# Moving work within the first unit, around the last sums and in the last tile of a hybrid decoder layer

## The chip, the cores and the metric

One Trainium2 chip, all 8 of its cores. Each core runs the same program on one batch element and no data passes between cores. The metric is the device time of the slowest core, in microseconds (us); the kernel before takes 966.92 us, the median of 3 runs (966.31 to 967.08).

## The reference

x is (8, 4096, 1024) float32. Per batch element:

```python
xn = rms_norm(x, ln_g)                       # over 1024
b_gate, c_gate, x_conv, g_conv, x_lru, g_lru = split(xn @ w_in)      # 6 x 1024 columns
y_conv = b_gate * causal_conv3(c_gate * x_conv)
y_conv = headwise_rms_norm(y_conv, 8 heads) * silu(g_conv)
u = causal_conv4(x_lru) + lru_conv_b
r, i = sigmoid(blockdiag(u, w_a) + b_a), sigmoid(blockdiag(u, w_i) + b_i)
a = exp(8 r log_sigmoid(lam)); drive = sqrt(1 - a*a) * (i * u)
h[t] = a[t] h[t-1] + drive[t]
y_lru = headwise_rms_norm(h, 16 heads) * silu(g_lru)
out = rms_norm(x + concat(y_conv, y_lru) @ w_out, final_g)
```

## The kernel before

A core works through 4 stretches of 1024 positions, and in each through 8 blocks of 128 channels: 32 units u = 0 to 31 (NU). In a unit TensorE makes six projections of one channel block, named X (x_lru), XC (x_conv), GL, GC (the two SiLU gates), CC (c_gate) and BB (b_gate), each in two halves of 512 positions, 8 matmuls of 128x512 a half. `proj(h, u, q)` (L455 on, the matmul at L465) makes the q-th of the 12 halves in the order of ORDER0 (unit 0), ORDER1 (units 1 to 8) or ORDER, in PSUM bank q % 4; it waits until the half that used the bank four earlier has been read. The gate maps R and I (`gate`, L512 and L515) need lUH, the bf16 copy of the convolved u; the head norm sums are `norm_conv` (NC, L524, L529) and `norm_lru` (NL, L540, L544). They and the output tiles take banks 4 to 7 in turn, in the order of the list `aux`.

The output projection runs 9 units behind: in unit u TensorE makes tile g = u - 9 of 128 rows in two halves (`out_half`, 16 matmuls of 128x512 each at L575). The first, out_half(0, 0) in unit 9, waits for all eight pieces of W_out:

```python
if g == 0 and i == 0:
    for q in range(8):
        h.wait_ge(d_wo[q], 16)
```

After the last unit, tiles 24 to 31 follow one another. Tiles 24 and 25 are split into an early part (14 of the 16 channel blocks) and a late part of the two blocks that the last unit makes (`final_c` L1032, `final_l` L1040).

Every engine has its own program, an order written out by hand, and runs it strictly in that order; only semaphore waits bind the engines. There is no planner. SP issues plain loads, stores and the transposes of rows into xnT (`transpose_x`, L279), one row tile per unit. GpSimd issues the loads that change f32 into bf16: `cast_w(h, u + 2)` (L352), the 1536 KB of weights of unit u + 2, which begins when the last BB matmul of unit u is done (`h.wait_ge(e_proj["BB"], 2 * (u - 2) + 2)`, with u + 2 for its u), and behind it in the same unit `load_wout(h, u)` (L357), piece u of W_out. GpSimd also takes the roots (`pow_in` L362, `pow_out` L367) that turn a mean square into a scale.

At the start, x tiles 0 to 7 and the weights of X, XC, GL, GC and CC are loaded as f32 by SP. ScalarE squares each x tile (`square_row`, L691) and takes its root by Ln and Exp (`rstd_in`, L697, L700); VectorE makes the scaled rows (`mk_xn`, L1092), TensorE transposes them through PSUM (`transposes`, L551), VectorE or ScalarE (`copy_xT`, tiles 4 and 5, L704) copies them to xnT (`put_xT`, L1097), VectorE casts the five weights (`cast_first`, L1147). X of unit 0 is made in quarters of 128 positions (`proj_first`, L478). Then ScalarE copies and taps X (L712, L724), VectorE adds three more taps (L967) and casts lUH (L975). At the end `end_act` and `end_dve` finish the last tile with its own root on ScalarE.

## Time and profile before

| | |
|---|---|
| profiled execution | 966.73 us |
| its slowest core's span (core 5) | 965.6 us |
| spans of the eight cores | 963.1 to 965.6 us |
| TensorE busy | 945.4 us, 98% |
| VectorE busy | 790.8 us, 82% |
| ScalarE busy | 821.2 us, 85% |
| GpSimd busy | 151.9 us, 16% |
| DMA read and written | 166 GB/s over the span |

The page describes one execution on its slowest core. PE is TensorE's matmuls, PEld its weight loads, DVE is VectorE, ACT ScalarE, POOL GpSimd, SP the queue that issues DMAs. An engine's busy share says how near it is to setting the time; its waits say who held it up. The rows below are from core 5 where none is named.

### The profile page before, as it was taken

How to read it: one execution, taken by the hardware profiler on the slowest of the kernel's cores; microseconds unless marked ns; L12 is line 12 of the kernel's file. 1: busy time of each engine (PE TensorE's matmuls, PEld its weight loads, DVE VectorE, ACT ScalarE, POOL GpSimd, SP SyncE). 2: the span in 40 equal slices, each digit the busy share in tenths (PEclk: the TensorE clock that was granted, in tenths of full speed). 3: DMA queues.
4: the chain of work that ended last, by engine and by line, in shares of the span. 5: the costliest groups of instructions: out<-in, count | busy, mean ns of one | idle time of the engine just before them, and what ended most of it. 6: DMA issues, size and time to landing. Idle time of an engine off the chain costs nothing.

```text
span 965.6 us, 16923 instructions; the slowest of 8 cores (963.1 to 965.6 us)
## 1 busy us (share of the span) xinstructions
PE 945.4 (98%) x4656; PEld 420.3 (44%) x4656; DVE 790.8 (82%) x849; ACT 821.2 (85%) x1173; POOL 151.9 (16%) x274
## 2 busy tenths in 40 slices
PE   5999999999999999999999999999999999999997
PEld 3544444444444444444444444444444444444443
DVE  4799999998888888888888898888787787788544
ACT  5799999999988988988988988988888988888522
POOL 1222222221111112221112211111000001100000
PEclk9999999999999999999999999999999999999999
DMA  8888877787545566455566555655334555330342
GB/s 256 166 153 151 135 131 134 132 150 143 100 111 118 106 135 138 106 110 119 105 134 140 107 109 119 104 113 120 71 79 81 99 110 109 76 79 18 96 171 109
DMA packets 47467, 114.51 MB, mean 119 GB/s; under 512 B 28177, under 2 KB 28305, under 8 KB 43538
## 3 DMA queue, kind: packets, MB, share of 16 engines
q0 software_dynamic: 6624, 53.48, 34.8%
q1 hardware_dynamic: 40322, 59.59, 22.0%
q8 instruction: 42, 0.69, 0.3%
q14 instruction: 47, 0.39, 0.1%
q10 hardware_dynamic: 432, 0.37, 0.1%
HBM read 143.83 MB, written 16.78 MB: 166 GB/s over the span
## 4 chain that ended last, share of the span: by engine, by line
PE 94%; ACT 2%; DMA 1%; DVE 1%; issue 1%; SPq 0%; POOL 0%; ACTq 0%; DVEq 0%; POOLq 0%
PE ps L465 67%; PE ps L575 22%; PE ps L512 1%; DMA Y<-x 1%; PE ps L524 1%; PE ps L515 1%; PE ps L540 1%; ACT cS L691 0%; PE ps L544 0%; SPq L267 0%; PE ps L529 0%; DVE l L1059 0%; POOL sti L362 0%; ACT xnT L704 0%; PE ps L478 0%
## 5 line engine op out<-in xcount | busy, mean ns | idle before, releaser
L465 PE MATMUL ps<-xnT,wbuf 128*128 128x512 bf16 x3056 | 682.6, 380 | 0.8 <-ACT l L724 0.5
L465 PEld LDWEIGHTS ps<-xnT,wbuf 128*128 128x128 bf16 x3056 | 295.3, 98 | 370.0 <-issue 22.6
L575 PE MATMUL ps<-wout,Y 128*128 128x512 bf16 x1024 | 230.5, 381 | 0.3 <-ACT cA L813 0.3
L575 PEld LDWEIGHTS ps<-wout,Y 128*128 128x128 bf16 x1024 | 100.5, 98 | 122.4 <-issue 2.9
L967 DVE SCALAR_TENSOR_TENSOR l<-l,PAR,l 128x1024 f32<-128x1024 f32 x96 | 123.2, 1283 | 11.9 <-ACT l L724 3.0
L1002 DVE SCALAR_TENSOR_TENSOR cB<-cA,PAR,cB 128x1024 f32<-128x1024 f32 x64 | 82.1, 1283 | 6.6 <-POOL cA L389 3.4
L367 POOL TENSOR_TENSOR sto<-sto,mhalf 128x1 f32<-128x1 f32 x31 | 30.5, 984 | 356.1 <-DVE sto L1077 356.1
L1105 DVE TENSOR_TENSOR xr<-ps,xr 128x512 f32<-128x512 f32 x56 | 38.3, 687 | 52.7 <-PE ps L575 52.7
L1059 DVE TENSOR_TENSOR_SCAN l<-l,HS 128x1024 f32<-128x1024 f32 x32 | 75.2, 2351 | 7.5 <-DVE l L1051 7.5
L746 ACT ACTIVATE cSG<-ps 128x512 f32<-128x512 f32 x64 | 37.8, 591 | 34.1 <-PE ps L465 33.8
L1045 DVE SCALAR_TENSOR_TENSOR l<-l,l 128x1024 f32<-128x1024 f32 x32 | 39.2, 1224 | 31.1 <-ACT l L761 31.1
L813 ACT ACTIVATE cA<-ps,epsb 128x512 f32<-128x512 f32 x64 | 40.5, 687 | 16.3 <-PE ps L524 16.3
L753 ACT ACTIVATE l<-ps,PAR 128x512 f32<-128x512 f32 x64 | 44.6, 698 | 8.9 <-PE ps L512 6.9
L691 ACT ACTIVATE cS<-xin 128x1024 bf16<-128x1024 f32 x28 | 30.4, 1084 | 24.0 <-DVE xin L1105 24.0
L691 ACT ACTIVATE cS<-xr 128x1024 bf16<-128x1024 f32 x27 | 28.5, 1057 | 25.9 <-DVE xr L1105 25.9
L362 POOL TENSOR_TENSOR sti<-sti,mhalf 128x1 f32<-128x1 f32 x24 | 28.7, 1198 | 118.9 <-DVE sti L1071 118.9
L400 POOL COPY HS<-l 128x1 f32<-128x1 f32 x32 | 19.7, 615 | 174.1 <-DVE l L1059 174.1
L724 ACT ACTIVATE l<-ps,PAR 128x512 f32<-128x512 f32 x64 | 46.5, 783 | 0.0
L1051 DVE TENSOR_TENSOR l<-l 128x1024 f32<-128x1024 f32 x32 | 39.2, 1226 | 8.2 <-ACT l L773 7.5
L1008 DVE TENSOR_TENSOR cB<-ps,cB 128x512 f32<-128x512 f32 x64 | 41.2, 686 | 3.2
L740 ACT ACT_TABLE_LOAD x32 | 41.1, 1283 | 1.9 <-PE ps L465 1.4
L988 DVE TENSOR_TENSOR cA<-ps,cB 128x512 f32<-128x512 f32 x64 | 41.8, 684 | 1.0 <-PE ps L465 0.9
(104 smaller groups left out, 1143.0 us busy)
## 6 DMA issues: line engine op xcount, KB each, us to landing
wbuf<-w_in_r POOLq DMA_DIRECT2D x30, 1536.0 KB, 14.6
xin<-x SPq DMA_DIRECT2D x28, 512.0 KB, 5.3
xr<-x SPq DMA_DIRECT2D x28, 512.0 KB, 14.1
out<-xr SPq DMA_DIRECT2D x27, 512.0 KB, 2.7
Y<-x SPq DMA_DIRECT2D x8, 512.0 KB, 11.4
wout<-w_out_r POOLq DMA_DIRECT2D x8, 512.0 KB, 15.7
l<-w_in_r SPq DMA_DIRECT2D x4, 512.0 KB, 13.8
out<-xin SPq DMA_DIRECT2D x4, 512.0 KB, 2.7
```

The lines of the kernel that those rows point to most:

```text
L465: last = h.matmul(b, lhsT=wbuf[s][:, kk, k, :], rhs=xnT[m % 2][:, k, half(i)], start=(k == 0), stop=(k == NK - 1))
L575: last = h.matmul(bank[b], lhsT=y_block(m, t, c), rhs=wout[:, c, half(i)], start=(c == 0), stop=(c == 15))
L691: h.activation(out=junk, in_=buf, func=AF.Square, accum_out=acc[:, 0:1]).then_inc(a_SQ, 1)
L724: h.activation(out=l2[u % 2][:, half(i)], in_=pbank(u, "X", i), func=AF.Identity, scale=PW(j, P_LW + 3), bias=PW(j, P_LB)).then_inc(a_U, 1)
L740: h.activation(out=l5[u % 2][:, half(i)], in_=pbank(u, "GL", i), func=AF.Silu).then_inc(a_SL, 1)
L753: h.activation(out=l3[:, half(i)], in_=bank[abank("R", n)], func=AF.Tanh, scale=0.5, bias=PW(u % 8, P_BAH)).then_inc(a_TR, 1)
L813: h.activation(out=cA[:, half(i)], in_=bank[abank("NC", n)], func=AF.Ln, scale=1.0 / 128, bias=epsb[:]).then_inc(a_LC, 1)
L967: h.scalar_tensor_tensor(out=b[:], in0=l1[:, 3 - k:TS + 3 - k], scalar=PW(j, P_LW + 3 - k), in1=b[:], op0=ALU.mult, op1=ALU.add).then_inc( ...
L988: h.tensor_tensor(out=cA[:, 2 + i * H:2 + (i + 1) * H], in0=pbank(u, "CC", i), in1=cB[:, half(i)], op=ALU.mult).then_inc(v_CX, 1)
L1002: h.scalar_tensor_tensor(out=cB[:], in0=cA[:, 2 - k:TS + 2 - k], scalar=PW(j, P_CW + 2 - k), in1=cB[:], op0=ALU.mult, op1=ALU.add).then_in ...
L1008: h.tensor_tensor(out=cB[:, half(i)], in0=pbank(u, "BB", i), in1=cB[:, half(i)], op=ALU.mult).then_inc(v_Y, 1)
L1059: h.tensor_tensor_scan(out=l2[u % 2][:], data0=l3[:], data1=l4[:], initial=HS[:, j:j + 1], op0=ALU.mult, op1=ALU.add).then_inc(v_H, 1)
```

## The change

Unit 0 and what comes ahead of it: CC's two halves go ahead of GL's and GC's second half, both also ahead of the gates, and TensorE makes XC's first half ahead of the transposes of tile 4. Tiles 5 and 6 get their roots from GpSimd (with `stat_in` on VectorE) instead of ScalarE; ScalarE casts GL's weights; tiles 5 and 6 instead of 4 and 5 are copied by ScalarE. ScalarE's and VectorE's orders in unit 0 change. W_out's pieces are issued in units 1 to 8 instead of 0 to 7. SP issues the load of a row tile ahead of the transpose in each unit. In unit NU = 32 the second half of output tile 23 comes ahead of the norm sums. The second half of the last tile is made, added and squared in two quarters of 256 columns.

```diff
@@ -28,12 +28,16 @@
          ("CC", 0), ("XC", 1), ("CC", 1), ("GC", 1), ("BB", 0), ("BB", 1))
 
 ORDER0 = (("X", 0), ("XC", 0), ("GL", 0), ("X", 1), ("GC", 0), ("XC", 1),
-          ("GL", 1), ("GC", 1), ("CC", 0), ("CC", 1), ("BB", 0), ("BB", 1))
+          ("CC", 0), ("CC", 1), ("GL", 1), ("GC", 1), ("BB", 0), ("BB", 1))
 
 ORDER1 = (("X", 0), ("X", 1), ("XC", 0), ("XC", 1), ("CC", 0), ("GL", 0),
           ("GC", 0), ("GL", 1), ("CC", 1), ("GC", 1), ("BB", 0), ("BB", 1))
 
 FIRST = ("X", "XC", "GL", "GC", "CC")
+
+CAST_BY_DVE = ("X", "XC", "GC", "CC")
+
+ROOT_BY_ACT = (0, 1, 2, 3, 4, 7)
 
 P_CW, P_LW, P_LB, P_BA, P_BI, P_LAM, P_CG, P_LG = 0, 3, 7, 8, 9, 10, 11, 12
 P_C, P_C2, P_BAH, P_BIH = 13, 14, 15, 16
...
@@ -166,16 +170,22 @@
 
     def xt_done(g):
 
-        if g in (4, 5):
-            return a_XT, g - 3
-        return v_XT, g + 1 if g < 4 else g - 1
+        if g in (5, 6):
+            return a_XT, g - 4
+        return v_XT, g + 1 if g < 5 else g - 1
+
+    def pow_at(g):
+
+        return g - 4 if g < 8 else g - 5
 
     LAST = NG - 1
     last_x, last_p = xr_of(LAST)[0], xr_of(LAST - 3)[0]
 
     def w_ready(u, kind):
-        if u == 0 and kind in FIRST:
-            return v_W, FIRST.index(kind) + 1
+        if u == 0 and kind == "GL":
+            return a_W, 1
+        if u == 0 and kind in CAST_BY_DVE:
+            return v_W, CAST_BY_DVE.index(kind) + 1
         if u < 2:
             return d_wk[u][KINDS.index(kind)], 16
         return d_w[u % 2], 16 * (u // 2)
@@ -208,11 +218,13 @@
     for u in range(NU + 9):
         if out_of(u) is not None:
             aux.append(("O", 2 * out_of(u)))
+        if u == NU:
+            aux.append(("O", 2 * out_of(u) + 1))
         if 1 <= u <= NU:
             aux += [("NC", 2 * u - 2), ("NC", 2 * u - 1)]
         if 1 <= u <= NU and quartered(u - 1):
             aux += [("NL", 2 * u - 2), ("NL", 2 * u - 1)]
-        if out_of(u) is not None:
+        if out_of(u) is not None and u != NU:
             aux.append(("O", 2 * out_of(u) + 1))
         if 1 <= u <= NU and not quartered(u - 1):
             aux += [("NL", 2 * u - 2), ("NL", 2 * u - 1)]
@@ -319,8 +331,8 @@
         load_x(h, 8)
         load_x(h, 9)
         for u in range(NU + 9):
+            load_x(h, u + 10)
             transpose_x(h, u + 8)
-            load_x(h, u + 10)
             if u == 2:
                 h.wait_ge(e_g, 2)
                 h.dma_start(out=fgb[:], in_=bass.AP(fg_d.tensor, 0, [[0, 128], [1, D]])).then_inc(d_fg, 16)
...
@@ -412,6 +424,8 @@
         h.wait_ge(p_ini, NINI)
         halo_x(h, 0)
         halo_a(h, 0)
+        pow_in(h, 5)
+        pow_in(h, 6)
         h.wait_ge(d_ws[FIRST.index("GL")], 16)
         h.dma_start(out=gw_in, in_=gw_d.rearrange("p (g e) -> p g e", e=64)).then_inc(d_gw, 16)
         cast_kind(h, 0, 5)
@@ -433,8 +447,8 @@
                     halo_a(h, u)
                 save_a(h, u)
                 cast_w(h, u + 2)
-                if u < 8:
-                    load_wout(h, u)
+                if 1 <= u <= 8:
+                    load_wout(h, u - 1)
                 save_h(h, u)
 
 
...
@@ -575,6 +589,19 @@
             last = h.matmul(bank[b], lhsT=y_block(m, t, c), rhs=wout[:, c, half(i)], start=(c == 0), stop=(c == 15))
         if part != "early":
             last.then_inc(e_O, 1)
+
+    def out_quarter(h, q):
+
+        m, t = divmod(LAST, 8)
+        if q == 2:
+            b = aux_free(h, "O", 2 * LAST + 1)
+        else:
+            b = abank("O", 2 * LAST - 2)
+            h.wait_ge(v_O, 2 * LAST - 1)
+        for c in range(16):
+            last = h.matmul(bank[b][:, 0:256], lhsT=y_block(m, t, c), rhs=wout[:, c, q * 256:(q + 1) * 256],
+                            start=(c == 0), stop=(c == 15))
+        last.then_inc(e_O, 1)
 
     def pe_program(h):
         h.wait_ge(p_one, 1)
@@ -613,12 +640,12 @@
                 proj(h, u, 11)
                 continue
             if u == 0:
+                proj(h, u, 1)
                 transposes(h, 4)
-                proj(h, u, 1)
                 transposes(h, 5)
-                transposes(h, 6)
                 proj_first(h, 4)
                 proj_first(h, 5)
+                transposes(h, 6)
                 transposes(h, 7)
                 proj(h, u, 2)
                 proj_first(h, 6)
@@ -636,6 +663,7 @@
             if out_of(u) is not None and out_of(u) not in (NG - 8, NG - 7):
                 out_half(h, out_of(u), 0)
             if u == NU:
+                out_half(h, out_of(u), 1)
                 out_half(h, NG - 8, 0, "early")
             if 1 <= u < NU:
                 proj(h, u, 3)
@@ -646,7 +674,10 @@
                 norm_lru(h, u - 1, 1)
             if 1 <= u < NU:
                 proj(h, u, 4)
-            if out_of(u) is not None and out_of(u) not in (NG - 8, NG - 7):
+            if out_of(u) == LAST:
+                out_quarter(h, 2)
+                out_quarter(h, 3)
+            elif out_of(u) is not None and u != NU and out_of(u) not in (NG - 8, NG - 7):
                 out_half(h, out_of(u), 1)
             if u < NU:
                 if u == 0:
@@ -655,16 +686,14 @@
                 proj(h, u, 6)
                 if u == 0:
                     proj(h, u, 7)
-                    proj(h, u, 8)
-                    proj(h, u, 9)
                 gate(h, u, 0, 0)
                 gate(h, u, 0, 1)
                 gate(h, u, 1, 0)
                 gate(h, u, 1, 1)
                 if u:
                     proj(h, u, 7)
-                    proj(h, u, 8)
-                    proj(h, u, 9)
+                proj(h, u, 8)
+                proj(h, u, 9)
                 proj(h, u, 10)
                 proj(h, u, 11)
 
...
@@ -837,12 +866,17 @@
         h.wait_ge(a_last, 1)
         h.activation(out=st[:, 3:4], in_=st[:, 0:1], func=AF.Identity, scale=1.0 / D, bias=epsb[:]).then_inc(a_last, 1)
         h.wait_ge(v_O, 2 * LAST + 2)
-        h.activation(out=junk[:, half(1)], in_=last_x[:, half(1)], func=AF.Square, accum_out=st[:, 1:2]).then_inc(a_last, 1)
+        h.activation(out=junk[:, 512:768], in_=last_x[:, 512:768], func=AF.Square, accum_out=st[:, 1:2]).then_inc(a_last, 1)
         h.wait_ge(a_last, 3)
-        h.activation(out=st[:, 0:1], in_=st[:, 1:2], func=AF.Ln, scale=1.0 / D, bias=st[:, 3:4]).then_inc(a_last, 1)
+        h.activation(out=st[:, 0:1], in_=st[:, 1:2], func=AF.Identity, scale=1.0 / D, bias=st[:, 3:4]).then_inc(a_last, 1)
+        h.wait_ge(v_O, 2 * LAST + 3)
         h.wait_ge(a_last, 4)
-        h.activation(out=st[:, 2:3], in_=st[:, 0:1], func=AF.Exp, scale=-0.5).then_inc(a_last, 1)
+        h.activation(out=junk[:, 768:], in_=last_x[:, 768:], func=AF.Square, accum_out=st[:, 1:2]).then_inc(a_last, 1)
         h.wait_ge(a_last, 5)
+        h.activation(out=st[:, 3:4], in_=st[:, 1:2], func=AF.Ln, scale=1.0 / D, bias=st[:, 0:1]).then_inc(a_last, 1)
+        h.wait_ge(a_last, 6)
+        h.activation(out=st[:, 2:3], in_=st[:, 3:4], func=AF.Exp, scale=-0.5).then_inc(a_last, 1)
+        h.wait_ge(a_last, 7)
         h.wait_ge(v_last, 1)
         h.activation(out=last_p[:, half(0)], in_=last_p[:, half(0)], func=AF.Copy, scale=st[:, 2:3]).then_inc(a_end, 1)
         h.wait_ge(a_end, 1)
@@ -857,14 +891,18 @@
         h.wait_ge(p_ini, NINI)
         for g in range(8):
             square_row(h, "in", g)
-            rstd_in(h, g)
+            if g in ROOT_BY_ACT:
+                rstd_in(h, g)
             if g == 0:
                 h.wait_ge(d_par, 16)
                 h.activation(out=PAR[:, :, P_C], in_=PAR[:, :, P_LAM], func=AF.Exp, scale=-1.0).then_inc(a_par, 1)
                 h.wait_ge(a_par, 1)
                 h.activation(out=PAR[:, :, P_C], in_=PAR[:, :, P_C], func=AF.Ln, bias=oneb[:]).then_inc(a_par, 1)
-        copy_xT(h, 4)
         copy_xT(h, 5)
+        h.wait_ge(d_ws[FIRST.index("GL")], 16)
+        h.activation(out=wbuf[0][:, KINDS.index("GL"), :, :].rearrange("p k e -> p (k e)"), in_=w_stage["GL"][:],
+                     func=AF.Copy).then_inc(a_W, 1)
+        copy_xT(h, 6)
         h.wait_ge(v_par, 3)
         for u in range(NU + 9):
             if 1 <= u <= 8:
@@ -898,19 +936,19 @@
                 copy_x(h, u, 0)
                 tap_x(h, u, 0)
                 copy_xc(h, u, 0)
-                silu_l(h, u, 0)
                 copy_x(h, u, 1)
                 tap_x(h, u, 1)
+                silu_l(h, u, 0)
                 silu_c(h, u, 0)
                 copy_xc(h, u, 1)
-                silu_l(h, u, 1)
-                silu_c(h, u, 1)
                 square_row(h, "in", 8)
                 tanh_r(h, u, 0)
                 tanh_r(h, u, 1)
+                silu_l(h, u, 1)
                 tanh_i(h, u, 0)
                 tanh_i(h, u, 1)
                 square_row(h, "in", 9)
+                silu_c(h, u, 1)
                 mult(h, u)
                 decay(h, u)
                 sq_y(h, u)
...
@@ -1113,17 +1151,23 @@
         h.scalar_tensor_tensor(out=buf[:], in0=buf[:], scalar=st_o[g % 2][:, 2:3], in1=fgb[:],
                                op0=ALU.mult, op1=ALU.mult).then_inc(v_F, 1)
 
-    def end_product(h, i):
-
-        buf, sr, so, n = xr_of(LAST - 3)
-        h.wait_ge(so, 16 * n)
-        h.wait_ge(v_O, 2 * LAST + i + 1)
-        h.tensor_tensor(out=last_p[:, half(i)], in0=last_x[:, half(i)], in1=fgb[:, half(i)], op=ALU.mult).then_inc(v_last, 1)
+    def add_quarter(h, q):
+        b = abank("O", 2 * LAST + 1 if q == 2 else 2 * LAST - 2)
+        cols = slice(q * 256, (q + 1) * 256)
+        h.wait_ge(e_O, 2 * LAST + q)
+        h.tensor_tensor(out=last_x[:, cols], in0=bank[b][:, 0:256], in1=last_x[:, cols], op=ALU.add).then_inc(v_O, 1)
+
+    def end_product(h, cols, n):
+
+        buf, sr, so, k = xr_of(LAST - 3)
+        h.wait_ge(so, 16 * k)
+        h.wait_ge(v_O, 2 * LAST + n)
+        h.tensor_tensor(out=last_p[:, cols], in0=last_x[:, cols], in1=fgb[:, cols], op=ALU.mult).then_inc(v_last, 1)
 
     def end_dve(h):
-        end_product(h, 1)
-        h.wait_ge(v_last, 2)
-        h.wait_ge(a_last, 5)
+        end_product(h, slice(768, 1024), 3)
+        h.wait_ge(v_last, 3)
+        h.wait_ge(a_last, 7)
         h.tensor_scalar(out=last_p[:, half(1)], in0=last_p[:, half(1)], scalar1=st_o[LAST % 2][:, 2:3], scalar2=None,
                         op0=ALU.mult).then_inc(v_end, 1)
 
@@ -1165,11 +1209,13 @@
             put_xT(h, g - 1)
         cast_first(h, "XC")
         put_xT(h, 3)
-        for g in (4, 5, 6):
-            mk_xn(h, g)
-        cast_first(h, "GL")
+        mk_xn(h, 4)
+        stat_in(h, 5)
+        mk_xn(h, 5)
+        stat_in(h, 6)
+        put_xT(h, 4)
+        mk_xn(h, 6)
         mk_xn(h, 7)
-        put_xT(h, 6)
         put_xT(h, 7)
         cast_first(h, "GC")
         cast_first(h, "CC")
@@ -1203,18 +1249,18 @@
                 tap_u(h, u, 3)
                 spread_gates(h)
                 cast_u(h, u)
-                spread_exchanged(h)
                 mul_c(h, u, 0)
                 mul_c(h, u, 1)
                 tap_c(h, u, 0)
                 stat_in(h, 8)
                 tap_c(h, u, 1)
-                mk_xn(h, 8)
                 tap_c(h, u, 2)
-                iu(h, u)
-                stat_in(h, 9)
+                spread_exchanged(h)
                 mul_b(h, u, 0)
                 mul_b(h, u, 1)
+                iu(h, u)
+                mk_xn(h, 8)
+                stat_in(h, 9)
                 drive(h, u)
                 scan(h, u)
                 continue
@@ -1222,6 +1268,8 @@
                 fold(h, u - 1)
             if out_of(u) is not None:
                 add_out(h, out_of(u), 0)
+            if u == NU:
+                add_out(h, out_of(u), 1)
             if 1 <= u <= NU:
                 gate_c(h, u - 1)
             if u < NU:
@@ -1232,8 +1280,11 @@
             if 1 <= u <= NU:
                 gate_l(h, u - 1)
             if out_of(u) == LAST:
-                end_product(h, 0)
-            if out_of(u) is not None:
+                end_product(h, half(0), 1)
+                add_quarter(h, 2)
+                end_product(h, slice(512, 768), 2)
+                add_quarter(h, 3)
+            elif out_of(u) is not None and u != NU:
                 add_out(h, out_of(u), 1)
             if 1 <= u <= NU:
                 final_c(h, u - 1)
```

## Rows read from the trace of the kernel before

**Rows 1.** The page, busy time of TensorE: us, share of the span, instructions.
```profile
PE 945.4 (98%) x4656; PEld 420.3 (44%) x4656; DVE 790.8 (82%) x849; ACT 821.2 (85%) x1173; POOL 151.9 (16%) x274
```

**Rows 2.** TensorE's waits, whole span: releaser, us in total, times, longest.
```profile
PE ps L540 <- ACT lUH L803: 0.6, 1, 0.6
PE ps L524 <- DVE cFO L1014: 0.5, 1, 0.5
```

**Rows 3.** Chain of waits, 220 to 250 us: start, us, what.
```profile
222.13 10.36 PE ps L465 x48
232.49 3.45 PE ps L575 x16
...
237.67 0.34 PE ps L524 x4
238.01 0.22 PE ps L540 x4
```

**Rows 4.** Timeline of GpSimd, 195 to 262 us: start, us, instruction, idle before.
```profile
205.97 0.54 POOL L357 DMA_DIRECT2D wout<-w_out_r  x1
...
227.85 0.58 POOL L352 DMA_DIRECT2D wbuf<-w_in_r  x1 [3.85 <-PE ps L465]
```

**Rows 5.** DMA issues after unit 7: count, KB each, us to landing.
```profile
wbuf<-w_in_r POOLq DMA_DIRECT2D x1, 1536.0 KB, 13.8
wout<-w_out_r POOLq DMA_DIRECT2D x1, 512.0 KB, 15.7
```

**Rows 6.** DMA issue at 227.85 us, after unit 8.
```profile
wbuf<-w_in_r POOLq DMA_DIRECT2D x1, 1536.0 KB, 14.4
```

**Rows 7.** Instructions of line 357, all eight W_out loads.
```profile
DMA to landing us min/median/max: 15.4/15.7/16.0
```

**Rows 8.** The page, DMA issues: row loads by SP.
```profile
xin<-x SPq DMA_DIRECT2D x28, 512.0 KB, 5.3
```

**Rows 9.** Timeline of TensorE, 11 to 32 us.
```profile
22.07 0.84 PE L551 MATMUL ps<-idb,xn 128*128 128x128 bf16 x8 [1.27 <-DVE xn L1092]
22.70 3.37 PE L465 MATMUL ps<-xnT,wbuf 128*128 128x512 bf16 x8
...
30.67 1.06 PE L478 MATMUL ps<-xnT,wbuf 128*128 128x128 bf16 x16
```

**Rows 10.** Timeline of VectorE, 20 to 35 us.
```profile
26.63 1.29 DVE L1092 SCALAR_TENSOR_TENSOR xn<-Y,sti,lng 128x1024 bf16<-128x1024 f32 x1 [0.25 <-PE ps L551]
...
34.13 1.28 DVE L967 SCALAR_TENSOR_TENSOR l<-l,PAR,l 128x1024 f32<-128x1024 f32 x1 [3.03 <-ACT l L724]
```

**Rows 11.** Timeline, 30 to 66 us.
```profile
45.87 1.28 ACT L769 ACT_TABLE_LOAD   x1
...
54.75 1.89 PE L465 MATMUL ps<-xnT,wbuf 128*128 128x512 bf16 x8 [0.48 <-ACT l L724]
```

**Rows 12.** Timeline, 924.5 to 926.5 us: a root by way of GpSimd.
```profile
925.00 0.15 DVE L1077 TENSOR_SCALAR sto<-sto 128x1 f32<-128x1 f32 x1 [1.46 <-ACT cS L691]
...
925.95 1.28 DVE L1113 SCALAR_TENSOR_TENSOR xin<-xin,sto,fgb 128x1024 f32<-128x1024 f32 x1 [0.80 <-POOL sto L367]
```

**Rows 13.** Timeline of GpSimd, 40 to 52 us.
```profile
44.03 1.60 POOL L362 TENSOR_TENSOR sti<-sti,mhalf 128x1 f32<-128x1 f32 x1 [10.36 <-DVE sti L1071]
```

**Rows 14.** Timeline, 895 to 966 us.
```profile
894.75 4.91 PE L575 MATMUL ps<-wout,Y 128*128 128x512 bf16 x22
...
902.39 57.53 PE L575 MATMUL ps<-wout,Y 128*128 128x512 bf16 x258 [0.31 <-ACT cA L813]
...
909.60 1.28 DVE L1040 SCALAR_TENSOR_TENSOR Y<-l,PAR,l 128x1024 bf16<-128x1024 f32 x1
...
960.81 0.63 ACT L840 ACTIVATE cS<-xr 128x512 bf16<-128x512 f32 x1 [1.45 <-DVE xr L1105]
```

**Rows 15.** Stretches of core 5; the third column from the right is the granted clock.
```profile
903.00:904.00 1.00, 1.00 (x4) 0.31 (x3) 0.00 (x0) 1.00 (x2) 0.00 (x0) 0.50 0.00 0
```

**Rows 16.** Spans of the cores: us, mean granted clock.
```profile
core 6: 964.7 us, clock 0.997
```

More of the change, by code:

```diff
@@ L138, in build_program @@
     d_ws = [sem("d_ws" + k) for k in FIRST]
-    v_W = sem("v_W")
+    v_W, a_W = sem("v_W"), sem("a_W")
     d_wk = [[sem("d_wk%d%s" % (u, k)) for k in KINDS] for u in range(2)]
@@ L360, in pow_in @@
         s = g % 8
-        h.wait_ge(v_IS, g - 7)
+        h.wait_ge(v_IS, pow_at(g))
         h.tensor_tensor(out=st_i[s][:, 2:3], in0=st_i[s][:, 1:2], in1=mhalf[:], op=ALU.pow).then_inc(p_PI, 1)
@@ L446, in proj @@
         if kind == "X" and m == 0:
-            h.wait_ge(*xt_done(5))
+            h.wait_ge(*xt_done(6))
             h.wait_ge(*xt_done(7))
@@ L698, in rstd_in @@
                      bias=epsb[:]).then_inc(a_LI, 1)
-        h.wait_ge(a_LI, g + 1)
+        h.wait_ge(a_LI, ROOT_BY_ACT.index(g) + 1)
         h.activation(out=st_i[s][:, 2:3], in_=st_i[s][:, 1:2], func=AF.Exp, scale=-0.5).then_inc(a_RI, 1)
@@ L1082, in mk_xn @@
         s = g % 8
-        if g < 8:
-            h.wait_ge(a_RI, g + 1)
+        if g in ROOT_BY_ACT:
+            h.wait_ge(a_RI, ROOT_BY_ACT.index(g) + 1)
         else:
-            h.wait_ge(p_PI, g - 7)
+            h.wait_ge(p_PI, pow_at(g))
         if g >= 2:
```

## The prediction

> **What bounds the kernel now.** First the page's busy shares: TensorE is busy 98% of the span [rows 1], so only what lengthens or fills TensorE's own time counts. Next TensorE's waits: beside those for the first normalised rows, before 30 us, the reader sees two at the turn from the last projection to the last output tiles, 0.6 and 0.5 us [rows 2]. Between 60 and 890 us the same view has not one wait: there the other engines have slack, and whatever TensorE gains at the start it keeps. Last the chain of waits [rows 3], which is matmuls end to end; it gives the price of a full-rate matmul, 3.45 us for 16, or 0.216 us. The profiled execution took 966.73 us, 1.13 us over its slowest core's span of 965.6 us, and 0.2 us under the median of 966.92 us. I sum against 966.73.
>
> **The edit nobody would look at: load_wout one unit later.** GpSimd issues W_out's eight pieces in units 1 to 8 where it did so in 0 to 7. Each stands behind cast_w(u+2), which waits until TensorE has finished BB of unit u, the unit's last projection. Piece 7 was therefore issued at 205.97 us, after unit 7 [rows 4], and landed 15.7 us later [rows 5], at 221.7, well before its reader. It will now be issued after unit 8, right behind the weight load that rows 4 show at 227.85 with 0.58 us of issue: at 228.43. The reader is out_half(0, 0), which waits for all eight pieces and begins at 232.49, three projections into unit 9 [rows 3]. The cover was a whole unit; what is left of it is 4.1 us against a landing of 15.4 to 16.0 us over the eight pieces [rows 7]. The weight load ahead takes 13.8 us at unit 7 and 14.4 us at unit 8 [rows 5, 6], so I take the upper end and a little more, 16.1 us: landing at 244.5, wake 0.1. TensorE stands still from 232.5 to 244.6: **+12.1 us** (ends: 15.4 gives 11.4; 18 gives 14.0, for a core whose load shares memory badly). Queued behind that wait on TensorE are projection 3, the norm sums and everything after, and ScalarE and VectorE run dry behind them, so nothing of it is made good later.
>
> A TensorE that stood so long restarts at the low clock level. At half rate a matmul of 512 columns takes 0.42 us: 8 of them took 3.37 us after the pause at 22 us [rows 9], and at 903 us the granted clock was 0.50, of the 2.4 GHz level that is 1.2 GHz [rows 15]; that stretch cost 57.53 - 258 x 0.216 = 1.9 us [rows 14]. **+2.1 us** (1.6 to 2.8), since the slowest of eight cores sets the time.
>
> **Start.** Before, the last half of X ends at 30.67 + 1.06 = 31.73 [rows 9]. The row behind it is mk_xn(7), begun at 26.63 when TensorE's transposes of tile 5 were done [rows 10]; those were late because the XC projection ran at half rate after a pause of 1.27 us [rows 9]. The new order puts that projection ahead of transposes(4), where its inputs already lie, so it fills the pause and probably keeps the clock. Then VectorE sets the pace. Roots of tiles 5 and 6 go over stat_in, GpSimd and back: in the end phase this takes 0.95 us from stat_in to the row product [rows 12], which puts mk_xn(5) at 22.9 (square 5 is done at 21.9, as before), 24.2 its end, then stat_in(6) and put_xT(4) within the 0.95 us of the second root, mk_xn(6) at 25.2 and mk_xn(7) at 26.5. So removing GL's cast from VectorE and two roots from ScalarE only pays for the detour; no time falls out of mk_xn(7). What falls out is behind it: transposes at 27.95, 0.45, GL's projection 1.73, the two X quarters 0.89: X ends at 31.0, 0.7 us earlier. ScalarE's GL cast (no row shows it there; VectorE's product of as many elements takes 1.29 [rows 10], ScalarE's square of half as many 0.63 [rows 14]; I take 1.1) ends near 27.4 and copy_xT(6) near 28.6, both beside this.
>
> After that ScalarE copies and taps X's second half before the table load for SiLU (1.28 us), so VectorE's taps, at 34.13 before [rows 10], begin 1.5 us after X instead of 2.4: near 32.6. The gates then need lUH near 38.2, and TensorE, with CC ahead of GL's second half, comes there at 37.9: a new wait of 0.3 us, nothing. ScalarE reaches the Exp table load, 45.87 before [rows 11], near 44.5, and the projection that waited for it, 54.75 before [rows 11], can start near 53.4, also where TensorE's own work ends. BB's sums sit ahead of iu and mk_xn(8), which takes away the wait for cB (0.4 us, within this). 1.35 us by this count; I take **-1.0 us**, because the rearranged first transposes still leave pauses of 0.3 to 1.2 us, and some cores may fall to the low clock a few us later than now. Ends: the gain can't exceed 1.27 us of pause, 1.64 us of lost clock and 0.9 of ScalarE order, 3.8 us; a loss of 2 us comes if both roots are blocked (1.60 instead of 0.55 us each [rows 13, 12]).
>
> In rows 13 a root on GpSimd took 1.60 us while VectorE multiplied two SBUF operands. The Trainium skill, page "SBUF — State Buffer", section "SBUF: two separate sides", says that VectorE and GpSimd take a shared port pair as an exclusive lock. By that rule the new root 6 is free of it, as put_xT(4) reads PSUM, and the sum stays at 976.4; if both roots were blocked all the same, the start would lose its 1.0 us and another 1.1, 978.5 us.
>
> **End of the projections.** Before, TensorE waited 0.5 and 0.6 us for the last norm inputs [rows 2] and once more for ScalarE. Its 22 full-rate matmuls from 894.75 end at 894.75 + 22 x 0.216 = 899.5, the next run starts at 902.39 [rows 14], and the eight short norm matmuls between them cost 0.34 + 0.22 us where nothing waits [rows 3]: 2.3 us were empty. The second half of output tile 23 (16 matmuls, 3.45 us) now stands ahead of them: its bank and add don't depend on them, and it ends at 902.9, when all three inputs lie. **-2.3 us** on every core. On this core the clock also fell there (1.9 us); core 6 spans 964.7 without it [rows 16], so for the slowest core only 965.6 - 964.7 = **-0.9 us** of this comes on top. (Ends: -2.0 and -4.2 together.) What is late next is final_l, 909.60 + 1.28 before [rows 14]; it moves to about 909.5 since add_out no longer stands ahead of it, and the first matmuls that need it come 42 matmuls after the sums, at 912.7.
>
> **Last tile in pieces.** The same columns, 3.45 us. After the last matmul an add and a square of 256 columns stand where 512 did. The square of 512 took 0.63 us [rows 14]; that of 256 lies between all and half of it, and I take 0.42, as some of it is fixed; the add before it shrinks by some 0.27 in the same way: **-0.5 us** (0 to -0.65). The earlier pieces' work (960.3 at the latest) lies ahead of the last piece.
>
> **Loads ahead of transposes** on SP: both wait for the same row; the load comes 1.3 us earlier, the transpose 0.5 us later, read more than 5 us afterwards: 0. Other moved instructions of unit 0 lie in VectorE's and ScalarE's slack: 0, inside the start's bounds.
>
> **Sum:** 12.1 + 2.1 - 1.0 - 2.3 - 0.9 - 0.5 = +9.5. 966.73 + 9.5 = 976.2; with the 0.2 of the median, **976.4 us**.
>
> **Rivals.**
> 1. W_out comes in time, the other side. Loads of the same size on SP land 5.3 us after issue [rows 8]. If piece 7 did that, it would be there at 233.8: a wait of 1.3 us and no lost clock, total 1.3 - 4.7 = -3.4, 963.5 us. It decides below a landing of about 8.8 us. For it: nothing else is new on the queues at 228. Against: all eight pieces took 15.4 to 16.0 behind the same weight load. 4%.
> 2. The start backfires: blocked roots (+2.1 against none), and the clock low through GL's projection (+0.9) instead of the gain of 1.0. 976.4 + 1.0 + 2.0 = 979.4. The pauses speak for it, the filled 1.3 us against. 7%.
> 3. The filler doesn't do what it says: the norm sums, now 2.9 us later, push final_l past 912.7 and TensorE waits there instead. If final_l kept its distance of 10.7 us from the sums it would end at 913.8, 1.1 us late: 977.5. 5%.
> 4. The restart is not slow, or the start gains its full 3.8: 973.5. 6%.
> My forecast: 78%, 974.3 to 978.6. Within 0.2% (1.9 us, what a measurement can tell from no change): needs landing near 10 us, 1%. Faster 4%, slower 95%. Range 973.6 to 979.2.
>
> **What would show it.** In TensorE's waits one row of about 12 us for a DMA into wout, at the first out_half, and after it granted clock 0.50 for some us; the load issued near 227.5. Taps near 32.6, table load near 44.5. No waits at 900, and norm matmuls near the 903rd us plus 13. The last square about 0.4 us. I am wrong if that wait is absent or under 9 us, or if the start loses.

## The result, and the profile after

The changed kernel takes 978.29 us (median of four executions, of which three take 977.23, 977.49 and 979.09) against 966.62 for the kernel before on the same chip: ratio 1.0117, 95% interval 1.0097 to 1.0137. It is slower, by 11.3 us by that ratio. The fourth execution, of 1153 us, had one die at a lower clock and is left out of the ratio, as is below every execution over 1.5% above the fastest of its kernel. The profiled execution took 977.49 us; its slowest core, core 6, spans 976.4 us, and the others 972.5 to 975.7.

TensorE's waits in the profile after (releaser: us in total, times, longest), to be read against [rows 2]:

```profile
PE ps L589 <- DMA wout<-w_out_r: 12.6, 1, 12.6
PE ps L565 <- DVE xn L1130: 8.9, 4, 4.5
...
PE ps L589 <- ACT cA L842: 0.8, 1, 0.8
```

The first row is the forecast wait; the last was not forecast. The chain of waits over the first (start, us, what), against [rows 3]:

```profile
226.81 0.57 POOL wbuf L364
227.37 16.29 DMA wout<-w_out_r
243.66 0.35 issue
244.01 6.22 PE ps L589 x16
250.22 1.73 PE ps L479 x8
```

The W_out piece is issued right behind unit 10's weight load and lands 16.3 us later (13.8 to 16.3 over the eight cores). The 16 matmuls behind it take 6.22 us, where [rows 3] have 3.45: 2.8 us lost. The stretches of the same core (us, busy TensorE, TensorE's weight loads, VectorE, ScalarE, GpSimd; then granted clock, DMA share, GB/s) show why:

```profile
243.00:247.00 4.00, 2.99 (x8) 1.09 (x9) 0.00 (x0) 0.00 (x0) 0.00 (x0) 0.50 0.01 1
247.00:251.00 4.00, 4.00 (x15) 1.61 (x14) 0.60 (x1) 0.00 (x0) 0.00 (x0) 0.71 0.00 0
```

The granted clock is 0.50, the 1.2 GHz level, after the stand, and VectorE and ScalarE have run dry. DMA idles too: this piece was the last transfer in flight.

The first unit, TensorE (timeline of core 6: start, us, instruction, idle before), against [rows 9, 11]:

```profile
20.77 1.89 PE L479 MATMUL ps<-xnT,wbuf 128*128 128x512 bf16 x8
22.49 0.61 PE L565 MATMUL ps<-idb,xn 128*128 128x128 bf16 x8
...
30.01 1.06 PE L492 MATMUL ps<-xnT,wbuf 128*128 128x128 bf16 x16
...
38.33 1.39 PE L529 MATMUL ps<-lUH,gw 128*128 128x512 bf16 x4 [0.23 <-DVE lUH L1013]
...
53.80 1.89 PE L479 MATMUL ps<-xnT,wbuf 128*128 128x512 bf16 x8
```

XC runs at full rate (1.89 us for 8, 3.37 before), X ends at 31.07, and projection 4 of unit 1 starts at 53.80 instead of 54.75. VectorE, ScalarE and GpSimd in the same unit (timelines):

```profile
23.00 1.28 DVE L1130 SCALAR_TENSOR_TENSOR xn<-Y,sti,lng 128x1024 bf16<-128x1024 f32 x1 [0.87 <-POOL sti L374]
...
32.60 4.07 DVE L1005 SCALAR_TENSOR_TENSOR l<-l,PAR,l 128x1024 f32<-128x1024 f32 x3 [2.03 <-ACT l L753]
...
44.83 1.28 ACT L798 ACT_TABLE_LOAD   x1
...
50.02 1.63 POOL L374 TENSOR_TENSOR sti<-sti,mhalf 128x1 f32<-128x1 f32 x1 [7.98 <-DVE sti L1109]
51.61 2.13 POOL L407 COPY HC<-cA 128x2 f32<-128x2 f32 x1
53.69 0.58 POOL L364 DMA_DIRECT2D wbuf<-w_in_r  x1
```

Forecast were 22.9 for mk_xn(5), 32.6 for the taps and 44.5 for the table load. The last three rows were not in the forecast. In the kernel before, the same three were:

```profile
49.62 0.55 POOL L362 TENSOR_TENSOR sti<-sti,mhalf 128x1 f32<-128x1 f32 x1 [4.00 <-DVE sti L1071]
50.13 0.18 POOL L395 COPY HC<-cA 128x2 f32<-128x2 f32 x1
50.28 0.58 POOL L352 DMA_DIRECT2D wbuf<-w_in_r  x1
```

In the changed kernel root and copy stand beside VectorE's drive (50.02, 1.23 us) and scan (51.42, 2.35 us), and unit 2's weights are asked for 3.4 us later.

The end of the projections and the last tile (timeline), against [rows 14]:

```profile
917.32 0.41 PE L538 MATMUL ps<-cFO,ones 64*64 64x512 bf16 x4
917.56 0.39 PE L554 MATMUL ps<-lUH,ones 64*64 64x512 bf16 x4
918.72 48.94 PE L589 MATMUL ps<-wout,Y 128*128 128x512 bf16 x226 [0.77 <-ACT cA L842]
967.49 3.66 PE L602 MATMUL ps<-wout,Y 128*128 128x256 bf16 x32
...
971.83 0.42 ACT L874 ACTIVATE cS<-xr 128x256 bf16<-128x256 f32 x1 [0.41 <-DVE xr L1158]
```

The pause in front of the norm sums is gone, and 0.77 us behind them is new. No clock falls here: 226 matmuls take 226 x 0.2165 = 48.9 us.

### The profile page after: what moved, and what is told of

The parts are those of the page before. It is cut to its first block, busy times and chain, and to the rows that moved or that the text cites. A ratio compares the mean times of both kernels' runs of the same rounds, so it can differ in the third digit from the quotient of the medians.

```text
span 976.4 us, 16967 instructions; the slowest of 8 cores (972.5 to 976.4 us)
## 1 busy us (share of the span) xinstructions
PE 945.3 (97%) x4672; PEld 421.9 (43%) x4672; DVE 790.9 (81%) x852; ACT 821.6 (84%) x1173; POOL 155.1 (16%) x276
## 3 DMA queue, kind: packets, MB, share of 16 engines
q1 hardware_dynamic: 40322, 59.59, 20.4%
## 4 chain that ended last, share of the span: by engine, by line
PE 94%; DMA 3%; DVE 1%; issue 1%; ACT 1%; SPq 0%; POOL 0%; DVEq 0%; ACTq 0%; POOLq 0%
PE ps L479 67%; PE ps L589 23%; DMA wout<-w_out_r 2%; DMA Y<-x 1%; PE ps L526 1%; PE ps L529 1%; PE ps L538 1%; PE ps L554 1%; PE ps L602 0%; PE ps L543 0%; PE ps L558 0%; DVE xn L1130 0%; DVE l L1005 0%; SPq L279 0%; ACT cS L720 0%
## 5 line engine op out<-in xcount | busy, mean ns | idle before, releaser
L589 PE MATMUL ps<-wout,Y 128*128 128x512 bf16 x1008 | 228.0, 382 | 13.3 <-DMA wout<-w_out_r 12.6
L1005 DVE SCALAR_TENSOR_TENSOR l<-l,PAR,l 128x1024 f32<-128x1024 f32 x96 | 123.2, 1284 | 11.6 <-POOL l L387 2.2
L374 POOL TENSOR_TENSOR sti<-sti,mhalf 128x1 f32<-128x1 f32 x26 | 30.9, 1188 | 141.7 <-DVE sti L1109 140.0
L720 ACT ACTIVATE cS<-xr 128x1024 bf16<-128x1024 f32 x27 | 28.5, 1056 | 23.1 <-DVE xr L1143 22.9
L753 ACT ACTIVATE l<-ps,PAR 128x512 f32<-128x512 f32 x64 | 46.5, 783 | 0.0
L1070 DVE SCALAR_TENSOR_TENSOR Y<-cSG,PAR,cA 128x1024 bf16<-128x1024 f32 x32 | 40.9, 1277 | 2.8 <-ACT cA L847 2.8
## 6 DMA issues: line engine op xcount, KB each, us to landing
xr<-x SPq DMA_DIRECT2D x28, 512.0 KB, 12.6
```

Source lines behind the costliest of these rows:

```text
L589: last = h.matmul(bank[b], lhsT=y_block(m, t, c), rhs=wout[:, c, half(i)], start=(c == 0), stop=(c == 15))
L720: h.activation(out=junk, in_=buf, func=AF.Square, accum_out=acc[:, 0:1]).then_inc(a_SQ, 1)
L753: h.activation(out=l2[u % 2][:, half(i)], in_=pbank(u, "X", i), func=AF.Identity, scale=PW(j, P_LW + 3), bias=PW(j, P_LB)).then_inc(a_U, 1)
L1005: h.scalar_tensor_tensor(out=b[:], in0=l1[:, 3 - k:TS + 3 - k], scalar=PW(j, P_LW + 3 - k), in1=b[:], op0=ALU.mult, op1=ALU.add).then_inc( ...
L1070: h.scalar_tensor_tensor(out=y_of(m, 0, j), in0=tiles8(cSG[u % 2][:]), scalar=PW(j, P_CG), in1=tiles8(cA[:, 0:TS]), op0=ALU.mult, op1=ALU. ...
```

## How the runs were measured against each other

A core's time is split where projection 4 of unit 1 begins: what lies ahead is the start (mean over eight cores, in us), what lies behind is the distance to the end of the span. That tells the start from the middle and the end on every core, which the time of the slowest core can't. The kernels below were timed on three chips, each beside the kernel before, which took 966.60, 966.72 and 966.97 us there, so ratios compare better than times.

| kernel | start | distance |
|---|---|---|
| before | 54.75 | 909.2 to 909.5; core 5, clock low near 903 us, 910.9 |
| after | 53.67 | 919.6 to 922.6 |
| W_out late alone | 54.79 | 921.4 to 923.2 |
| start alone | 53.87 | 909.1 to 909.3; three cores with the low clock at the end 910.8 to 910.9; core 1, 913.2 |
| filler alone | 54.88 | 907.8 to 908.0 |
| after, W_out as before | 53.52 | 907.3 to 907.5 |
| that, last half whole | 53.62 | 907.8 to 907.9; core 0, slowed by its loads, 938.8 |

The mean of the start has a spread of its own. Eight kernels hold the same start edits as the changed one and give 53.31 to 54.09, mean 53.70; four have none of them and give 54.75 to 55.23, mean 54.91. A difference of 0.4 us in this column says nothing.

## Experiments

**W_out late alone** (the kernel before, with this one edit):

```diff
-                if u < 8:
-                    load_wout(h, u)
+                if 1 <= u <= 8:
+                    load_wout(h, u - 1)
```

> The kernel before with one edit: W_out's pieces are issued in units 1 to 8 instead of 0 to 7. Theory (the late piece costs all): one new wait of 11.5 to 13 us on a DMA into wout ahead of the first output half, then granted clock 0.50 for some us, 12 to 15 us in all, 979 to 982 us. Rival (the wait comes from the change's other edits, which bring TensorE to its first output tile earlier or shift the loads): less than 5 us, under 972 us.

980.37 us (979.77 to 981.06), ratio 1.0143 (1.0127 to 1.0159). Slowest core:

```profile
PE ps L575 <- DMA wout<-w_out_r: 11.3, 1, 11.3
```

The wait is 9.7 to 12.0 us over the cores. This one edit makes the whole loss, and more than the whole change loses.

**W_out as before** (the changed kernel, with the reverse of that edit).

> The changed kernel with W_out's pieces issued in units 0 to 7 again. Theory: no wait on wout, and what the other edits give is seen alone: start 1.0 to 1.5 us, filler 1.5 us and no fall of the clock near 900 us, pieces 0.5 us: 962 to 964 us against 966.6. Rival (the other edits gain nothing, the stall was smaller than thought): 966 us or more.

963.54 us (median of 7), ratio 0.997 (0.9958 to 0.9983); in the profile the spans are 959.9 to 962.2, and there is no wait for W_out. So the rest of the change gains some 3 us. One of the seven executions took 992 us, with one core at 991.0 and the others at 960 to 962; the last section comes back to it. Against the changed kernel the distance falls from 919.6-922.6 to 907.4: 12.2 to 15.2 us a core, the slowest core's 15.2 being its wait of 12.6 and its 2.8 of low clock, within 0.2.

**Last piece ahead of its unit's weights** (the changed kernel; pieces 0 to 6 stay a unit late):

```diff
+                if u == 8:
+                    load_wout(h, 7)
                 cast_w(h, u + 2)
-                if 1 <= u <= 8:
+                if 1 <= u <= 7:
                     load_wout(h, u - 1)
```

> The changed kernel; pieces 0 to 6 of W_out as there, in units 1 to 7 behind the weight load, and only piece 7, in unit 8, issued ahead of it. Theory (piece 7 is late because it waits for BB and then shares the queue with 1536 KB ahead of it): issue near 222 us, landing in 6 to 9 us as on the undisturbed cores of the kernel with every piece ahead, wait 0 to 1 us on every core, 963 to 964.5 us, no core above 965. Rival (any piece ahead of a weight load disturbs the transfers of some cores, as every piece ahead did near 66 us): some cores above 970 us.

964.95 us (median of 10, lowest 964.21), ratio 0.9984 (0.9975 to 0.9994). GpSimd's timeline, core 7, and the wait of the slowest but one, core 0:

```profile
224.35 0.57 POOL L369 DMA_DIRECT2D wout<-w_out_r  x1
228.16 0.53 POOL L364 DMA_DIRECT2D wbuf<-w_in_r  x1 [3.23 <-PE ps L481]
```

```profile
PE ps L591 <- DMA wout<-w_out_r: 2.0, 1, 2.0
```

The piece lands in 7.6 to 10.1 us. By the ratios, taking it past one queued load gives back 12.9 of the 14.2 us between the changed kernel and W_out as before; five cores still wait 1.0 to 2.0 us, so the theory's 0 to 1 was too good, and in one execution a core spans 966.1. The piece both goes out some 3 us earlier, since it need not wait for BB, and lands 5 to 8 us faster: the place behind the 1536 KB load costs, not the unit.

**Every piece ahead of its unit's weights** (the changed kernel with `load_wout(h, u - 1)` above `cast_w(h, u + 2)`).

> The changed kernel, W_out's pieces still in units 1 to 8, but each issued ahead of the unit's weight load instead of behind it. Theory A (place in the queue and the wait for BB make the piece late): piece 7 is issued near 223 us and lands in 5 to 8 us, before TensorE asks at 231.5: no wait, 962 to 965 us. Theory B (some 15 us is what this transfer takes by itself): it lands near 239, a wait of 6 to 8 us, 970 to 973 us.

983.98 us (977.93 to 989.54), ratio 1.0159 (1.0119 to 1.02). At unit 9 it is as the theory has it: piece 7 lands in 7.6 to 9.1 us and TensorE waits 0 to 1.0. The loss is elsewhere, and neither theory had it: cores 3, 4 and 7 span 979.4, 988.4 and 967.5 us, the others 959.6 to 963.5. Core 4's wait, and its DMA issues from 45 to 120 us (KB each, median us to landing):

```profile
PE ps L479 <- DMA wbuf<-w_in_r: 25.9, 1, 25.9
```

```profile
wbuf<-w_in_r POOLq DMA_DIRECT2D x3, 1536.0 KB, 36.0
xin<-x SPq DMA_DIRECT2D x3, 512.0 KB, 6.0
wout<-w_out_r POOLq DMA_DIRECT2D x2, 512.0 KB, 23.1
fgb<-final_g SPq DMA_DIRECT2D x1, 512.0 KB, 17.9
xnT<-xn SPq DMA_TRANSPOSE x3, 17.8
```

Unit 2's weights went out at 53.09 us, unit 1's row load at 63.49 and its transpose at 64.00, and piece 0 at 66.06, while these are under way. The transpose takes 46.5 us (median of this core's: 4.7) and unit 3's weights, issued at 69.08, 46.8.

**That, with the transpose ahead of the row load on SP:**

```diff
-            load_x(h, u + 10)
             transpose_x(h, u + 8)
+            load_x(h, u + 10)
```

> As the kernel with every piece of W_out ahead of its unit's weight load (978 to 990 us, since on three cores the transpose in flight near 66 us took 21 to 47 us and the loads beside it 26 to 38), but with SP's transposes ahead of its row loads again, so that the transpose of unit 1 starts 0.5 us before where it did. Theory (the transpose is slow where it still runs as the piece of W_out comes, so that half a microsecond does not help): some core above 968 us again, with a transpose above 15 us. Rival (the load in front of it brings it into the clash): no core above 965 us, no transpose above 10 us.

967.89 us (median of 8, lowest 967.12), ratio 1.0013 (1.0001 to 1.0025). In the profile unit 1's transposes take 4.9 to 11.6 us and no core spans over 966.3; in another execution one reaches 968.9. So neither theory nor rival is met in full. Of the 20.4 us over W_out as before 16.1 go away. On five cores TensorE still waits 1.2 to 2.6 us for W_out's last piece, which accounts for part of the 4.3 us left. Issuing the transpose first helps, then, but why is argued and not shown, and four executions on one chip stand beside eight on another.

**Start alone** (the kernel before with the first unit of the changed one: roots, casts, and the orders of the engines).

> The kernel before with the edits of unit 0 and ahead of it alone. Theory (the forecast's step): TensorE's first matmul behind the norm sum of unit 1 starts 1.0 to 1.5 us earlier on a core whose clock stays high, and all of it reaches the end: 965.1 to 965.8 us. Rival (pauses between the transposes cost the clock and the roots' detour the rest): no gain, 966.5 us or more.

965.94 us (median of 10), ratio 0.9992 (0.9983 to 1.0002), 0.8 us less, which the interval can't tell from nothing. The start is 0.9 us earlier, but three cores pay the low clock at the 900th us, which only the filler takes away, and core 1 waits 2.4 us for weights behind a transpose of 15.4 us. So a gain at the start need not reach the slowest core.

**Roots of tiles 5 and 6 on ScalarE again** (W_out as before):

```diff
-ROOT_BY_ACT = (0, 1, 2, 3, 4, 7)
+ROOT_BY_ACT = (0, 1, 2, 3, 4, 5, 6, 7)
```

> The changed kernel with W_out's pieces back in units 0 to 7, and the roots of tiles 5 and 6 on ScalarE again, so that stat_in of both and two waits for GpSimd leave VectorE. Theory (as forecast: the detour costs VectorE what it saves ScalarE): that start of unit 1's matmul within 0.5 us of the other, 963 to 964.2 us. Rival (ScalarE is the bound of the first rows and the detour is what gains the 1.1 us of the start): 1 us later, 964.5 us.

Median 976.30 (10 runs), ratio over the comparable ones 1.0007 (0.9985 to 1.0029); the four with no slowed core take 965.5 to 966.3, 2 to 3 us over W_out as before. The start is 1.8 us later in the mean (55.35), and 1.65 later than the mean of the eight kernels with the same start edits, so the theory of no more than 0.5 missed. It splits by the clock: the cores at full clock start at 53.3 to 53.9 (W_out as before: 52.6 to 53.5), five cores with a fall at 55.8 to 57.7 (there three, 53.3 to 54.8). TensorE of its core 7 (timeline, then stretches: us, busy, granted clock, DMA share, GB/s), and the stretch from 30 us on a core of W_out as before whose clock also fell:

```profile
27.57 1.01 PE L490 MATMUL ps<-xnT,wbuf 128*128 128x128 bf16 x8 [1.78 <-ACT xnT L731]
```

```profile
26.00:30.00 4.00, 2.43 (x24) 0.59 0.97 316
30.00:36.00 6.00, 6.00 (x35) 0.71 1.06 162
```

```profile
30.00:36.00 6.00, 6.00 (x41) 1.00 1.03 163
```

With the roots on ScalarE the copy of tile 5 comes later, and TensorE pauses 1.78 to 1.80 us for it on every core (0.60 to 1.15 in W_out as before). Three of the eight cores keep the full clock all the same, so the pause alone doesn't decide it. On core 7 the low clock reaches into the projections that run without a pause: six us at 0.71 of the clock do 1.7 us less work. The cores that stay at full clock start some 0.5 us later than such cores of W_out as before.

**XC's projection behind the transposes of tile 4** (W_out as before; `proj(h, u, 1)` one line lower).

> The changed kernel with W_out's pieces back in units 0 to 7, and TensorE's projection XC of unit 0 behind the transposes of tile 4 again, as in the kernel before. Theory (that projection fills TensorE's pause and keeps the clock up): on the mean of the cores the first matmul behind unit 1's norm sum starts 0.5 to 1.5 us later than with the edit, and 963.9 to 965 us come out. Rival (VectorE's rows set the pace, the projection only changes its place): under 0.3 us later, 963.5 us.

Median 974.67 (10 runs, 963.48 to 1041.53), ratio 1.0004 (0.9966 to 1.0043). Four executions take 963.5 to 964.1 like W_out as before, and the start is 0.4 us later (53.89), which lies within the spread of kernels whose start is the same. The clock falls on three cores in either profile. So the order I had credited with keeping the clock shows no effect. The profiled execution is one of the others: there core 0 spans 986.8 us, the rest 960.7 to 962.6. Its transpose of unit 1 took 46.6 us, and TensorE waits for weights:

```profile
PE ps L479 <- DMA wbuf<-w_in_r: 17.9, 2, 16.1
```

**Filler alone** (the kernel before, tile 23's second half ahead of the norm sums):

```diff
             if u == NU:
+                out_half(h, out_of(u), 1)
                 out_half(h, NG - 8, 0, "early")
```

> The kernel before with the second half of output tile 23 ahead of the last norm sums, alone. Theory (measured on the changed kernel: 1.4 us of waits and their issue go, one of 0.8 us comes for the bank of the first sum): 1.5 us less on every core and no fall of the clock near 903 us, 964.2 to 965.3 us. Rival (the wait only moves): 966.3 us or more.

965.12 us (median of 10), ratio 0.9982 (0.9972 to 0.9992), as the theory had it. The distance falls by 1.5 us on every core, the low clock at 903 us is seen on none, and the new wait is there:

```profile
PE ps L577 <- ACT cA L816: 0.8, 1, 0.8
```

**Early part of tile 24 between the sums of the two norms** (W_out as before):

```diff
-                out_half(h, NG - 8, 0, "early")
...
                 norm_conv(h, u - 1, 1)
+                if u == NU:
+                    out_half(h, NG - 8, 0, "early")
                 norm_lru(h, u - 1, 0)
```

> As the changed kernel with W_out's pieces back in units 0 to 7, and in unit 32 the early part of output tile 24 (14 matmuls, 3.0 us) stands between the sums of the convolution heads and those of the recurrent heads instead of ahead of both. Theory (the new wait of 0.8 us behind the sums is for a PSUM bank that ScalarE frees by its Ln of the first sum): the wait goes, 0.8 to 1.2 us less than with the pieces alone put back, 961.5 to 963 us. Rival (the wait only moves ahead of the recurrent sums): no difference.

963.47 us (962.99 to 963.86, median of 6), ratio 0.9967 (0.9955 to 0.9979). The 0.8 us wait is gone, but the distance is only 0.2 us shorter, and the time can't be told from W_out as before. TensorE of core 1 (timeline) shows why:

```profile
891.12 7.07 PE L589 MATMUL ps<-wout,Y 128*128 128x512 bf16 x32
898.28 0.64 PE L538 MATMUL ps<-cFO,ones 64*64 64x512 bf16 x4
898.85 3.19 PE L589 MATMUL ps<-wout,Y 128*128 128x512 bf16 x14
901.97 0.41 PE L554 MATMUL ps<-lUH,ones 64*64 64x512 bf16 x4
902.31 48.95 PE L589 MATMUL ps<-wout,Y 128*128 128x512 bf16 x226
```

From 891.12 to 902.31 are 11.19 us, of which the 46 output matmuls take 46 x 0.2165 = 9.96. The eight sums cost the other 1.23 us though TensorE waits for nobody. The same reckoning gives 1.45 us in W_out as before and in the filler alone, and 2.88 in the kernel before. By ratio and time this is the fastest kernel of the study, level with W_out as before and ahead of both given ones.

**Last half whole** (W_out as before, without the quarters).

> The changed kernel with W_out's pieces back in units 0 to 7 and the second half of the last tile whole again, as in the kernel before. Theory: from the last matmul to the end of the span 0.4 to 0.5 us more than with quarters, 963.9 to 964.1 us against 963.5. Rival (the last stores set the end and hide it): no difference in that distance.

963.77 us (median of 10, lowest 962.87), ratio 0.9977 (0.9961 to 0.9993). The distance grows by 0.4 us, and from the last matmul to the end of the span it is 5.8 us instead of 5.3. In three of the ten executions one or two cores are slowed as in the kernel with every piece ahead (969.62, 983.59 and 993.36 us); the profile is one of them, so its core 0 is left out here.

**Row loads ahead of transposes alone** (the kernel before with that order on SP).

> The kernel before with SP's row loads ahead of its transposes, alone. Theory: nobody waits for either, 966.3 to 967.2 us, no difference. Rival (a transpose that starts 0.5 us later meets the loads of GpSimd and takes longer, up to where unit 8 needs it): above 968 us on some cores.

966.80 us (median of 10) beside 966.97, ratio 1.0001 (0.9992 to 1.0011). Transposes land in a median of 4.4 to 5.4 us instead of 3.1 to 3.7; in this kernel nothing waits for them.

## The prediction, step by step

The time, 978.3, lies in the range, 1.9 us above the forecast; the median of the three executions that the ratio compares, 977.5, is 1.1 above. What sets it was named; several terms were off.

- **W_out's last piece, +12.1.** Landing 16.3 us against 16.1 on the slowest core, wait 12.6. Over the cores the landing is 13.8 to 16.3 and the wait 10.1 to 12.6: the 15.4 that I took as the low end (rows 7) was that of one core. Reading the queue ahead of the issue (rows 4 to 7) was enough. Shown by both the addition and the removal.
- **Restart, +2.1.** 2.8 us on the slowest core, the end of my range; on the others 1.6 to 2.4. This term and the wait before it, 0.7 and 0.5 us low, make most of the miss.
- **Start, -1.0.** The four kernels without the start edits have a mean of 54.91, the eight with them 53.70: 1.2. X's end, the taps and the table load fell within 0.4 us of the forecast. But the reason was partly wrong. The step "removing GL's cast from VectorE and two roots from ScalarE only pays for the detour" fails for the roots: put back on ScalarE they cost 1.7 to 1.8 us, through ScalarE's copy of tile 5 and the clock. GL's cast wasn't tried by itself. "It fills the pause and probably keeps the clock", of XC, shows no effect. Low clock at the start is left on two cores of the changed kernel (0.58 and 0.59 from 26 to 30 us), where the kernel before has it on five.
- **End of projections, -2.3 and -0.9.** The filler gives 1.4 to 1.5. Two steps failed. The first is the price of the eight sums, 0.56 us, which was read in the middle of a unit: here, in two groups, they cost 1.23 us even where TensorE waits for nobody, so 0.7 of the 2.3 us that I counted as empty weren't. Why they cost more here isn't shown. The second is "its bank and add don't depend on them": I followed the banks of tile 23's half, not those of the tile after. Banks go round in the order of `aux`, so with a half moved ahead tile 24's half meets the bank of the first norm sum, which ScalarE's Ln must read; hence a wait of 0.8 us, and "no waits at 900" was wrong. Taking it away by splitting the sums gives only 0.2 us. The 0.9 for the clock is right in kind: the fall there is seen on one core of the kernel before, on three of the start alone and on one of W_out late alone, and in no profile of a kernel with the filler. On the core that had it it cost 1.5 us (910.9 against 909.4), not 1.9; the subtraction in the forecast, 57.53 - 258 x 0.216, gives 1.8.
- **Last tile in pieces, -0.5.** 0.4 to 0.5; the last square is 0.42 as forecast.
- **Row loads first, 0.** Alone, 0. With unit 2's weights late and every piece of W_out ahead it is likely not nothing (984.0 with it, 967.9 without).
- **Not seen at all:** VectorE's new order in unit 0 brings GpSimd's root and copy beside drive and scan. "Other moved instructions of unit 0 lie in VectorE's and ScalarE's slack: 0" overlooked that GpSimd's weight load is queued behind them, 3.4 us later. In the changed kernel it costs nothing by itself; with W_out's pieces in units 0 to 7 it isn't free, as the last section shows. The Trainium skill, page "SBUF — State Buffer", section "SBUF: two separate sides", has VectorE and GpSimd exclude each other at a shared port pair; the trace agrees (1.63 and 2.13 us beside VectorE's two-operand work, 0.55 and 0.18 apart from it), and root 6, which I had argued free, took 0.55.

The rivals: W_out in time is refuted at its place, as a landing of 7.6 to 10.1 us needs the piece ahead of the weights. A start that backfires, a filler that does nothing and a restart at full clock are each refuted by the run that holds that part alone or by the rows above, and a start that gains its full 3.8 us by the 1.2 us measured.

## What to carry over

When a DMA is moved in a program, count what is queued ahead of it at the new place, and compare its landing with its reader. Here a half megabyte behind one and a half lands in 13.4 to 16.3 us, ahead of it in 7.6 to 10.1. When an operation that takes a buffer from a rotation is moved, follow the rotation one round on. Price a short group of instructions at the place where it will stand. And measure a start edit on every core against a common event, since the slowest core may be slow for another reason; even the mean over eight cores spreads by 0.8 us between kernels with the same start.

## What was not expected

A transpose by DMA that is issued while GpSimd's loads are under way can take ten times as long. The profiles of the kernels, each over its eight cores, show what unit 1's transpose (issued near 64 us) takes to land:

| kernel | unit 2's weights | W_out's first piece in | SP issues first | us to landing |
|---|---|---|---|---|
| before | early | unit 0 | transpose | 3.6 to 5.3 |
| filler alone | early | unit 0 | transpose | 3.6 to 4.4 |
| W_out late alone | early | unit 1 | transpose | 3.0 to 3.7 |
| row loads first alone | early | unit 0 | row load | 4.5 to 7.3 |
| start alone | late | unit 0 | transpose | 6.8 to 15.4 |
| after | late | unit 1 | row load | 5.3 to 6.7 |
| last piece ahead | late | unit 1 | row load | 5.7 to 7.2 |
| W_out as before | late | unit 0 | row load | 8.0 to 16.3 |

The late weights, a part of the start edits, and the piece in unit 0 lengthen it together. On single cores of four kernels (every piece ahead, roots on ScalarE, XC behind, last half whole) the transpose of unit 1 or 2 took 24 to 48 us; in all four, unit 2's late weights and W_out's first piece lie close to unit 1's. On such a core loads beside it take up to 53 us and TensorE waits 3 to 29. Executions with a core slowed like this are four of four with every piece ahead, one of seven with W_out as before, none of six with the sums split, three of ten with the last half whole, four of ten with the roots on ScalarE and at least five of ten with XC behind. There are none of 31 of the kernel before, of four of the changed kernel, of ten with the last piece ahead or of ten of the start alone. Every kernel that has them issues the row load ahead of the transpose. So delaying the pieces does relieve unit 1, and the kernel with only the last piece ahead, though 1.4 us slower in the median, is the steadier one. The kernels that share the late weights, the piece in unit 0 and the row load first ran on three chips, and how much of their frequency is the chip's isn't known. Where the piece's best place lies between the two, for instance with none in unit 0 and two in a later unit, wasn't tried. Why a transpose then takes tens of us, and in one execution but not in the next, stays open.
